# Moving the late modulation's weight loads to GpSimd's queue and the early FFN loads to the sync engine's

## The chip, the cores and the metric

The kernel runs on the 8 cores of one Trainium2 chip. Every core executes the same program on its own 64 of the 512 tokens; no core talks to another. The metric is the device time of one execution in microseconds, that of the slowest core. All the data is float32, and nearly all the weights are read whole by each core.

## The reference

One decoder layer over 512 tokens of width 1024. The function, cut to what matters here:

```python
mod = jax.nn.silu(c) @ w_ada[l] + b_ada[l]                # 6 rows of 1024, out of a 1024 x 6144 matrix
sh_m, sc_m, gt_m, sh_f, sc_f, gt_f = jnp.split(mod, 6, axis=-1)
h = rmsnorm(x, g_mix[l]) * (1.0 + sc_m[:, None]) + sh_m[:, None]
proj = h @ w_in[l]                                        # queries, keys, values of both head groups
o_a = moba_attention(qa, ka, heads_a(va), tab_a)
k_cmp = rmsnorm(compress(kv_heads(kc), ...), ...)         # and v_cmp: the compressed branch
o_b = nsa_attention(qb, k_cmp, v_cmp, k_s, v_s, k_w, v_w, gates, tab_b)
x = x + gt_m[:, None] * (concat(o_a, o_b) @ w_out[l])
h = rmsnorm(x, g_ffn[l]) * (1.0 + sc_f[:, None]) + sh_f[:, None]
gate, up = jnp.split(h @ w_gu[l], 2, axis=-1)
x = x + gt_f[:, None] * ((jax.nn.silu(gate) * up) @ w_down[l])
```

Two of the six modulation rows (`sc_m`, `sh_m`) are needed at the very start. The other four (`gt_m`, `sc_f`, `sh_f`, `gt_f`) are the **late modulation**.

## The kernel before

**Stages.** TensorE runs through five stages in an order written by hand: phase 1 (8 steps over the inner dimension: keys of the first head group and the inputs of the compressed branch, for all 512 tokens, each product in three passes of float32r halves), phase 2 (8 steps: keys and values of the second group, with the queries in between), phase 3 (8 steps: values of the first group, with the compression's first layer in between), attention over 12 score tiles, and the FFN (24 gate/up blocks, then 11 down blocks). Each engine has one program, and they meet at semaphores.

**What is loaded, and where to.** A load waits until its slot is free.
- `main`, 4 slots of 1 MB: the early modulation's weights `ada_e` (8 loads), `wq` (4), the compression's `w1` (4, shown as `w_dram` in the profile), the output projection `wo` (4), then FFN blocks. `mainw(j)` of the sync engine (SP) issues them and waits for `s_used`, which TensorE raises after each block of `main` that it has used up.
- The key and value weights `wkv` (24 loads of 384 or 256 KB): `keyval(w)` of SP, which waits for `s_wlo`: VectorE's `w_low` (L732) has made the low half, as ScalarE's `w_high` (L485) has made the high one. TensorE needs both.
- The late modulation's weights `ada_l`: 32 halves of 128 x 1024 (512 KB, rows of 4 KB), `late(h)` of SP (L335). The first 8 have a slot each (`ring_a`, `VA`, `biasb`), the others take the 4 slots in `ring_a` in turn and wait for `s_lc`, the count of halves that VectorE has added into `acc_l` (L747, L750). VectorE does that at fixed places of its program: after step h+1 of phase 1 for h < 7, half 8 just ahead of `w_low` of phase 2's fifth weight, halves 9 and 10 ahead of the seventh's, and so on; halves 28 to 31 come just before the FFN.
- FFN blocks: a ring of 18 slots, in the order z (4), c (2), m (3), n (3), w (the 4 of `main`), a (2, in `ring_a`). z is free when phase 3's products are done (`s_pw`), c after the compression (`s_kc`), m and n when the values of each head group are multiplied (`s_pvA`, `s_pvB`), w when the output projection has used its block, a when the late halves are added. Blocks 0 to 8 (z, c, m) are issued by GpSimd (L458), all others by SP (`ffn`, L403 and L406).

**Who issues in what order.** SP issues its loads in one written order, so that a load whose slot is not free holds back all those behind it. GpSimd issues the relative-position bias's round trip through DRAM (`bias_by_distance`, `near`), moves `kcE` to `Kst`, builds `R` out of it for the compression, and issues the first FFN blocks. ScalarE issues a few small loads. Semaphore names in the code: `s_used` is main_used, `s_wlo` w_lo, `s_lc` ada_l_added, `s_pw` w_used.

Of the kernel before, what the change touches and what calls it, by code (L numbers as in the profile page):

```python
# [76 lines left out]
def layer(nc, xT, xo, cols, shc, oneh, rel, off, gain, ada_e, ada_l, wkv1, wkv2, wq, w1, wo, gu0, gu1, dn,  # L77
# [5 lines left out]
    with ExitStack() as top:  # L83
# [3 lines left out]
        def sem(name):  # L87
            return top.enter_context(nc.semaphore(name))
# [123 lines left out]

        s_fp = [(sem(f"ffn{i}_in"), 16) for i in range(7)] + [(s_nin, 80), (s_kstin, 80)]
# [51 lines left out]
        def f_slot(f):  # L265
            kind, i = order_f[f % NS]
            return rings[kind][:, i, :]

        def f_sem(f):
            kind, i = order_f[f % NS]  # L270
            if f < 9:
                return s_fp[f]

            n = f // NS + (f % NS >= 9)
            if kind == "w":
                return s_m[i], 16 * (5 + n)
            return s_ex[kind][i], 16 * n
# [47 lines left out]
        def _(sp):  # L325
# [5 lines left out]
            def late(h):  # L331
                if h >= 8:

                    sp.wait_ge(s_lc, h - 7 if h < 12 else h - 3)
                sp.dma_start(late_slot(h), ada_l[h]).then_inc(late_sem(h)[0], 16)  # L335
                if h % KD == 5 and h < 3 * KD:
                    sp.wait_ge(s_lc, KD * (h // KD) + 1)
                    offset(h // KD + 1)

# [13 lines left out]

            def offset(v):
                sp.dma_start(offs[0:1, :], off[v:v + 1, :]).then_inc(s_off, 16)
# [8 lines left out]
            for kk in range(2, 4):  # L364
                mainw(kk)
                keyval(kk)
            late(0)
            for kk in range(4, KD):
                mainw(kk)
                late(kk - 3)  # L370
                keyval(kk)
            for h in range(5, 8):
                late(h)
            for j in range(4):
                mainw(I_Q + j)
                keyval(KD + 2 * j)
                keyval(KD + 2 * j + 1)
                late(8 + j)
            for j in range(4):
                mainw(I_C + j)  # L380
                late(12 + j)
                keyval(2 * KD + j)
            for j in range(4):
                late(16 + j)
                keyval(2 * KD + 4 + j)
            for j in range(4):
                mainw(I_O + j)
                late(20 + j)
            for h in range(24, 28):
                late(h)  # L390

            def ffn(f):
                kind, i = order_f[f % NS]
                if f >= NS:
                    sp.wait_ge(s_fu, f - NS + 1)
                elif kind == "n":
                    sp.wait_ge(s_pvB, 1)
                elif kind == "w":
                    sp.wait_ge(s_used, I_O + 1 + i)
                else:  # L400
                    sp.wait_ge(s_lc, 30 + 2 * i)
                if f < N_F - 1:
# [5 lines left out]
            for h in range(28, 32):  # L408
                late(h)
            for f in range(9, N_F):  # L410
                ffn(f)
# [4 lines left out]
        def _(pool):  # L416
# [13 lines left out]

            pool.wait_ge(s_bvs, 1)
            for c in range(4):
                pool.dma_start(bvd[:, c, 0:BVW - c, :], bvs[:, c:BVW, :]).then_inc(s_bvd, 16)

            pool.wait_ge(s_ev1, 2)
# [17 lines left out]
            for f in range(9):  # L453
                kind, i = order_f[f]
                if i == 0:

                    pool.wait_ge(*dict(z=(s_pw, N_KV), c=(s_kc, 1), m=(s_pvA, 1))[kind])
                pool.dma_start(f_slot(f)[:, 0:f_width(f)], f_src(f)).then_inc(f_sem(f)[0], 16)  # L458
# [977 lines left out]
```

## Time and profile before

| | |
|---|---|
| time of the two runs | 272.04 and 281.5 us, median 276.77 |
| the profiled execution | 270.86 us |
| its span on the slowest core (4) | 268.9 us; all cores 265.2 to 268.9 |
| mean granted TensorE clock | 0.979 (core 4), 0.972 to 0.986 (all) |
| TensorE, VectorE, ScalarE, GpSimd busy | 85%, 45%, 33%, 7% |
| moved by DMA on core 4 | 84.72 MB, 315 GB/s over the span |

The time of an execution is the span of its slowest core, from the first instruction to the last, and about 2 us around it. Busy shares are averages over the whole span. In the trace SPq is SP's queue (its instructions issue DMAs), DVE is VectorE, ACT ScalarE, POOL GpSimd, PE TensorE. DMA queue q1 carries what SP issues, q0 what GpSimd issues, q10 what ScalarE issues.

### The profile page before, as it was taken

The numbers are of one execution on the slowest core, as the hardware profiler recorded it, in microseconds if no ns is written. First come the engines' busy times: TensorE is split into PE (matmuls) and PEld (weight loads), VectorE is DVE, ScalarE is ACT, GpSimd is POOL, SyncE is SP. The second block draws the span as 40 slices with busy tenths as digits, with TensorE's granted clock in tenths as the row PEclk, the third lists the DMA queues.
The fourth block names the chain that finished last, engine by engine and source line by source line (L and its number), as shares of the span: only waits on it lengthen the run. The fifth ranks groups of instructions, "written<-read, shape, count | busy, mean of one in ns | idle before, by whom it ended". The sixth has DMA issues, their size and how long they took to land.

```text
span 268.9 us, 3327 instructions; the slowest of 8 cores (265.2 to 268.9 us)
## 1 busy us (share of the span) xinstructions
PE 229.5 (85%) x1280; PEld 135.5 (50%) x1280; DVE 121.2 (45%) x223; ACT 87.7 (33%) x174; POOL 20.0 (7%) x34
## 2 busy tenths in 40 slices
PE   3188989999999999899999977983999999577653
PEld 1066767668654687566785653431333334244332
DVE  0635287759463848348757879407401010100002
ACT  5513222323741186556337536333000000000000
POOL 5003000000407001000004020000000000000000
PEclk9999999999999999999999999998699999889999
DMA  7999999999999999988999999999999999999991
GB/s 159 311 327 340 310 339 335 338 310 317 324 297 365 313 336 318 337 298 257 278 326 322 336 336 336 341 335 347 336 347 324 310 350 337 347 336 345 352 282 46
DMA packets 18511, 84.72 MB, mean 315 GB/s; under 512 B 2443, under 2 KB 3116, under 8 KB 12608
## 3 DMA queue, kind: packets, MB, share of 16 engines
q1 hardware_dynamic: 15864, 72.76, 82.4%
q0 software_dynamic: 1808, 10.83, 12.0%
q10 hardware_dynamic: 824, 0.92, 1.2%
q8 instruction: 10, 0.16, 0.2%
q14 instruction: 5, 0.04, 0.0%
HBM read 83.64 MB, written 0.33 MB: 312 GB/s over the span
## 4 chain that ended last, share of the span: by engine, by line
PE 40%; DMA 40%; DVE 7%; ACT 5%; SPq 5%; issue 3%; DVEq 0%
PE ps L1035 16%; DMA main<-dn_dram 12%; DMA ringc<-gu_dram 10%; DMA ring_a<-ada_l_dram 9%; DMA KTb<-wkv_dram 8%; PE ps L1300 5%; PE ps L1046 3%; PE ps L1177 3%; PE ps L1230 3%; PE ps L1107 1%; PE ps L1134 1%; DVE acc_l L750 1%; PE ps L1116 1%; PE ps L1320 1%; SPq L352 1%
## 5 line engine op out<-in xcount | busy, mean ns | idle before, releaser
L1035 PE MATMUL ps<-whi,hhi 128*128 128x512 f32 x96 | 40.4, 421 | 1.2 <-ACT VB L587 1.2
L1035 PE MATMUL ps<-wlo,hhi 128*128 128x512 f32 x96 | 37.9, 395 | 0.0
L1035 PE MATMUL ps<-whi,hlo 128*128 128x512 f32 x96 | 37.9, 394 | 0.0
L750 DVE SCALAR_TENSOR_TENSOR acc_l<-ring_a,silc,acc_l 128x1024 f32<-128x1024 f32 x24 | 30.7, 1280 | 3.5 <-DMA ring_a<-ada_l_dram 2.8
L732 DVE TENSOR_TENSOR wlo<-wraw,whi 128x512 fp32r<-128x512 f32 (+1 forms) x20 | 16.7, 834 | 18.1 <-ACT whi L485 18.1
L1035 PEld LDWEIGHTS ps<-whi,hhi 128*128 128x128 f32 x96 | 18.3, 191 | 12.0 <-issue 6.1
L485 ACT ACTIVATE whi<-wraw 128x512 fp32r<-128x512 f32 (+1 forms) x20 | 14.2, 712 | 28.8 <-PE ps L1035 16.3
L1035 PEld LDWEIGHTS ps<-whi,hlo 128*128 128x128 f32 x96 | 18.3, 190 | 4.2
L1035 PEld LDWEIGHTS ps<-wlo,hhi 128*128 128x128 f32 x96 | 18.4, 191 | 3.2
L974 DVE TENSOR_TENSOR actn<-ps,sil 128x512 f32<-128x512 f32 (+1 forms) x3 | 1.9, 647 | 38.9 <-ACT sil L678 38.9
L1300 PE MATMUL ps<-ringz,xof 128*64 128x512 f32 (+1 forms) x64 | 15.3, 634 | 0.7 <-ACT xof L671 0.7
L981 DVE TENSOR_TENSOR h<-ps,mod 128x256 f32<-128x256 f32 x2 | 0.8, 420 | 31.8 <-PE ps L1320 31.8
L1320 PE MATMUL ps<-main,actT 128*64 128x256 f32 x64 | 7.8, 385 | 5.0 <-DMA main<-dn_dram 5.0
L630 ACT ACTIVATE PT<-ps 128x512 f32<-128x512 f32 x12 | 7.1, 597 | 15.0 <-PE ps L1116 15.0
L678 ACT ACTIVATE sil<-ps 128x512 f32<-128x512 f32 (+1 forms) x3 | 1.7, 562 | 31.0 <-PE ps L1300 31.0
L496 ACT ACTIVATE hhi<-buf,sh 128x512 fp32r<-128x512 f32 x8 | 5.8, 725 | 17.0 <-DVE buf L722 17.0
L996 PE MATMUL ps<-main,silc 128*32 128x256 f32 x128 | 10.3, 446 | 1.2 <-DVE sh L714 1.2
L1116 PE MATMUL ps<-shp,L 128*128 128x128 f32 x48 | 7.4, 281 | 4.4 <-DVE L L910 3.4
L1116 PEld LDWEIGHTS ps<-shp,L 128*128 128x128 f32 x48 | 5.3, 141 | 11.6 <-DVE L L910 7.3
L1300 PEld LDWEIGHTS ps<-ringz,xof 128*64 128x64 f32 x64 | 5.0, 158 | 9.8 <-issue 8.7
L1320 PE MATMUL ps<-ringm,actT 128*64 128x256 f32 x48 | 7.3, 468 | 2.8 <-DMA ringm<-dn_dram 2.8
L681 ACT ACTIVATE actT<-ps 128x512 f32<-128x512 f32 (+1 forms) x3 | 1.7, 562 | 21.9 <-PE ps L1286 21.9
(185 smaller groups left out, 369.3 us busy)
## 6 DMA issues: line engine op xcount, KB each, us to landing
ring_a<-ada_l_dram SPq DMA_DIRECT2D x28, 512.0 KB, 17.1
main<-ada_e_dram SPq DMA_DIRECT2D x8, 1024.0 KB, 18.3
main<-wq_dram SPq DMA_DIRECT2D x4, 1024.0 KB, 22.9
main<-w_dram SPq DMA_DIRECT2D x4, 1024.0 KB, 19.4
main<-wo_dram SPq DMA_DIRECT2D x4, 1024.0 KB, 10.0
ringz<-gu_dram POOLq DMA_DIRECT2D x4, 1024.0 KB, 17.8
main<-gu_dram SPq DMA_DIRECT2D x4, 1024.0 KB, 26.1
main<-dn_dram SPq DMA_DIRECT2D x4, 1024.0 KB, 33.3
```

Source lines behind the costliest of these rows:

```text
L485: nc.scalar.activation(split(0, w), raw_slot(w), ACT.Copy).then_inc(s_whi, 1)
L630: nc.scalar.activation(PT[:, t % 8, :], T_BANK[t % 2][:, :], ACT.Copy).then_inc(s_PTe, 1)
L732: TT(split(1, w), raw_slot(w), split(0, w).bitcast(F32), ALU.subtract).then_inc(s_wlo, 1)
L750: ins = STT(acc_l[:, :], w_, s_, acc_l[:, :], ALU.mult, ALU.add)
L996: mm = MM(MISC[q:q + 32, 256:512], view(silc[:, k:k + 1], [[0, 32]]), main[:, main_slot(e), 256 * k:256 * k + 256], start=(k < 4), stop=(k ...
L1035: mm = MM(bank[:, :], H[h][:, kk, P * t:P * t + P], split(p, w)[:, c0:c0 + 512], start=(kk == 0 and i == 0), stop=(kk == KD - 1 and i == 2))
L1046: mm = MM(Q_BANK[64 * a:64 * a + 64, :], ho[:, kk, :], main[:, main_slot(I_Q + j), c:c + HALF], start=(kk == 0), stop=(kk == KD - 1))
L1116: mm = nc.tensor.transpose(T_BANK[t % 2][:, P * j:P * j + P], L[:, t % 4, P * j:P * j + P], ident)
L1177: mm = MM(MISC[64 * kv:64 * kv + 64, 0:256], R[:, kv, c, :, :].rearrange("p g n -> p (g n)"), main[:, main_slot(I_C + j), 512 * c4 + 256 * ...
L1230: mm = MM(O_BANK[64 * a:64 * a + 64, :], mixT[:, kk, :], main[:, main_slot(j), c:c + HALF], start=(kk == 0), stop=(kk == KD - 1))
L1300: mm = MM(ps[1 + 2 * (s % 2) + b][64 * a:64 * a + 64, 0:w], h2T[:, kk, :], f_slot(f)[:, c:c + w], start=(kk == 0), stop=(kk == KD - 1))
L1320: mm = MM(Y_BANK[b][64 * a:64 * a + 64, 0:256], actT[:, i, :], f_slot(f)[:, c:c + 256], start=(i == 0), stop=(i == N_HID - 1))
```

## The change

All 32 halves of the late modulation are issued by GpSimd. Halves 1 to 7 now wait for `s_used` (half h until block h-1 of the early modulation is used). Half 0 is issued right after GpSimd's memsets; halves 1 to 7 come behind the bias's stores; 8 to 10 behind the `Kst` moves and the first `near` loads; 11 to 13 behind the building of `R`; 14 to 31 behind the second `near` loads. SP issues everything else, in the same order as before without the halves, and FFN blocks 0 to 8 with the waits that GpSimd had for them. The small `offs` loads (a row of `b_ada`) stay with SP, each with its wait for the first half of the row before. The compute engines' programs do not change; the FFN blocks' semaphores are renamed.

```diff
@@ f_sem
             kind, i = order_f[f % NS]
-            if f < 9:
-                return s_fp[f]
-
-            n = f // NS + (f % NS >= 9)
+            n = f // NS + 1
@@ the sync engine
-            def late(h):
-                if h >= 8:
-
-                    sp.wait_ge(s_lc, h - 7 if h < 12 else h - 3)
-                sp.dma_start(late_slot(h), ada_l[h]).then_inc(late_sem(h)[0], 16)
-                if h % KD == 5 and h < 3 * KD:
-                    sp.wait_ge(s_lc, KD * (h // KD) + 1)
-                    offset(h // KD + 1)
...
             for j in range(4):
                 mainw(I_C + j)
-                late(12 + j)
+                if j == 2:
+                    next_offset(2)
                 keyval(2 * KD + j)
             for j in range(4):
-                late(16 + j)
                 keyval(2 * KD + 4 + j)
             for j in range(4):
                 mainw(I_O + j)
-                late(20 + j)
-            for h in range(24, 28):
-                late(h)
+                if j == 2:
+                    next_offset(3)
...
-                elif kind == "n":
-                    sp.wait_ge(s_pvB, 1)
...
+                elif i == 0:
+                    sp.wait_ge(*dict(z=(s_pw, N_KV), c=(s_kc, 1), m=(s_pvA, 1), n=(s_pvB, 1))[kind])
...
-            for h in range(28, 32):
-                late(h)
-            for f in range(9, N_F):
+            for f in range(N_F):
                 ffn(f)
@@ GpSimd
+            def late(h):
+                if h >= 8:
+
+                    pool.wait_ge(s_lc, h - 7 if h < 12 else h - 3)
+                elif h:
+
+                    pool.wait_ge(s_used, h)
+                pool.dma_start(late_slot(h), ada_l[h]).then_inc(late_sem(h)[0], 16)
+
+            late(0)
             pool.wait_ge(s_bvs, 1)
...
+            for h in range(1, 8):
+                late(h)
             pool.wait_ge(s_ev1, 2)
...
             near_in(0)
+            for h in range(8, 11):
+                late(h)
             pool.wait_ge(s_kstin, 64)
...
+            for h in range(11, 14):
+                late(h)
 
             pool.wait_ge(s_bias, 1)
             near_in(1)
-
-
-            for f in range(9):
...
+            for h in range(14, 32):
+                late(h)
```

SP's queue from the last `w1` load to the first FFN loads, before. `ring_a<-ada_l_dram` is a late half, `wraw<-wkv_dram` a load of phase 3's weights, `main<-wo_dram` the output projection:

```order
L352 DMA main<-w_dram 128x2048
L335 DMA ring_a<-ada_l_dram 128x1024
L346 DMA wraw<-wkv_dram 128x512
L335 DMA ring_a<-ada_l_dram 128x1024
L346 DMA wraw<-wkv_dram 128x512
L335 DMA ring_a<-ada_l_dram 128x1024
L346 DMA wraw<-wkv_dram 128x512
L335 DMA ring_a<-ada_l_dram 128x1024
L346 DMA wraw<-wkv_dram 128x512
L335 DMA ring_a<-ada_l_dram 128x1024
L346 DMA wraw<-wkv_dram 128x512
L352 DMA main<-wo_dram 128x2048
```

The same stretch of SP's queue in the changed kernel, up to the first FFN blocks:

```order
L338 DMA main<-w_dram 128x2048 [waits main_used]
L332 DMA wraw<-wkv_dram 128x512 [waits w_lo] x5
L338 DMA main<-wo_dram 128x2048 [waits main_used] x3
L346 DMA offs<-off_dram 1x1024 [waits ada_l_added]
L338 DMA main<-wo_dram 128x2048 [waits main_used]
L389 DMA ringz<-gu_dram 128x2048 [waits w_used]
L389 DMA ringz<-gu_dram 128x2048 x3
```

The halves are gone from between the loads, and with them SP's waits for VectorE's sums, but for those of the small `offs` loads.

GpSimd's queue in the changed kernel, from its last memset on. `Kst`, `near` and `R` stand in this order in both; before, the FFN blocks z, c and m stood where the last row is:

```order
L422 DMA ring_a<-ada_l_dram 128x1024
L427 DMA bias_by_distance<-KTa 4x1024 [waits bv_sbuf]
...
L422 DMA ring_a<-ada_l_dram 128x1024 [waits main_used] x3
L422 DMA VA<-ada_l_dram 128x1024 [waits main_used] x2
L422 DMA biasb<-ada_l_dram 128x1024 [waits main_used] x2
L434 DMA Kst<-kcE 64x528 [waits p1_evac]
...
L422 DMA ring_a<-ada_l_dram 128x1024 [waits ada_l_added] x3
L445 ISA
L445 TENSOR_TENSOR R<-Kst,par 128x16x32 [waits kcv_moved]
L445 TENSOR_TENSOR R<-Kst,par 128x16x32 x3
L422 DMA ring_a<-ada_l_dram 128x1024 [waits ada_l_added] x3
L410 DMA near<-bias_by_distance 64x1x768 [waits bias_done]
L410 DMA near<-bias_by_distance 64x1x768
L422 DMA ring_a<-ada_l_dram 128x1024 [waits ada_l_added] x18
```

The halves moved in between GpSimd's own work, and so behind its waits (p1_evac, kcv_moved, bias_done).

## Rows read from the trace of the kernel before

**Rows 1.** The page: DMA share and GB/s in 40 slices of the span.

```profile
DMA  7999999999999999988999999999999999999991
GB/s 159 311 327 340 310 339 335 338 310 317 324 297 365 313 336 318 337 298 257 278 326 322 336 336 336 341 335 347 336 347 324 310 350 337 347 336 345 352 282 46
```

**Rows 2.** Stretches of core 4; last three columns: TensorE's clock, DMA share, GB/s.

```profile
56.00:112.00 56.00, 53.81 (x291) 37.32 (x289) 34.87 (x50) 27.15 (x60) 9.47 (x12) 1.00 1.00 323
112.00:144.00 32.00, 32.00 (x172) 22.37 (x170) 20.00 (x35) 17.20 (x29) 3.04 (x6) 1.00 0.93 295
144.00:260.00 116.00, 96.42 (x539) 44.05 (x538) 35.10 (x79) 24.29 (x54) 1.74 (x4) 0.96 1.00 336
```

**Rows 3.** The chain that ended last, its end: start, us, what.

```profile
200.64 27.50 DMA ringc<-gu_dram
228.14 32.99 DMA main<-dn_dram
...
261.17 3.27 PE ps L1320 x28
```

**Rows 4.** Stretch 112 to 144 us on core 1, same columns.

```profile
112.00:144.00 32.00, 32.00 (x176) 22.37 (x170) 19.95 (x34) 16.93 (x27) 2.76 (x6) 1.00 0.89 279
```

**Rows 5.** SP's own waits: us in total, times, longest.

```profile
SPq L335 <- DVE acc_l L750: 59.8, 17, 8.7
...
SPq L352 <- PE ps L1177: 0.5, 1, 0.5
```

**Rows 6.** The timeline of SP's queue: start, us, line, load.

```profile
106.09 0.61 SPq L346 DMA_DIRECT2D wraw<-wkv_dram  x1
115.40 0.33 SPq L335 DMA_DIRECT2D ring_a<-ada_l_dram  x1
...
121.47 0.42 SPq L352 DMA_DIRECT2D main<-wo_dram  x1
...
127.09 0.43 SPq L352 DMA_DIRECT2D main<-wo_dram  x1
```

**Rows 7.** TensorE's timeline: phase 3's second block of w1.

```profile
115.08 1.95 PE L1177 MATMUL ps<-main,R 128*64 128x256 f32 x16
```

**Rows 8.** Issue to landing of the late half issued at 119.6 us.

```profile
DMA to landing us min/median/max: 5.4/5.4/5.4
```

**Rows 9.** Issue to landing of the late half issued at 43.6 us (half 7).

```profile
DMA to landing us min/median/max: 20.0/20.0/20.0
```

**Rows 10.** GpSimd's timeline: the first FFN blocks.

```profile
140.96 2.15 POOL L458 DMA_DIRECT2D ringz<-gu_dram  x4 [38.47 <-PE ps L1035]
```

**Rows 11.** Issue to landing of the `wo` load issued at 130.8 us.

```profile
DMA to landing us min/median/max: 14.6/14.6/14.6
```

**Rows 12.** Queues from 144 to 188 us: packets, MB, time share.

```profile
q0 software_dynamic: 1283, 9.40, 62.0%
q1 hardware_dynamic: 1361, 5.23, 35.8%
```

**Rows 13.** Timelines of VectorE and TensorE in phase 1; brackets: idle before, ended by.

```profile
34.38 1.28 DVE L747 SCALAR_TENSOR_TENSOR acc_l<-ring_a,silc,offs 128x1024 f32<-128x1024 f32 x1 [3.40 <-DMA ring_a<-ada_l_dram]
```

**Rows 14.** The same, TensorE: blocks 3 and 7 of the early modulation.

```profile
36.00 1.07 PE L996 MATMUL ps<-main,silc 128*32 128x256 f32 x16 [0.73 <-DVE sh L714]
...
59.32 1.07 PE L996 MATMUL ps<-main,silc 128*32 128x256 f32 x16
```

**Rows 15.** ScalarE's timeline: phase 2's first weight.

```profile
67.97 0.63 ACT L485 ACTIVATE whi<-KTb 128x512 fp32r<-128x512 f32 x1 [2.86 <-DMA KTb<-wkv_dram]
```

**Rows 16.** Issue to landing of the two `near` loads issued at 72.1 and 72.6 us.

```profile
DMA to landing us min/median/max: 9.5/10.2/10.8
```

**Rows 17.** VectorE's timeline: half 8, and halves 9 and 10.

```profile
79.99 1.28 DVE L747 SCALAR_TENSOR_TENSOR acc_l<-ring_a,silc,offs 128x1024 f32<-128x1024 f32 x1
...
90.46 2.67 DVE L750 SCALAR_TENSOR_TENSOR acc_l<-ring_a,silc,acc_l 128x1024 f32<-128x1024 f32 x2
```

**Rows 18.** TensorE's timeline: phase 2's seventh weight.

```profile
99.27 0.48 PE L1035 MATMUL ps<-whi,hhi 128*128 128x512 f32 x1
```

More of the change, by code:

```diff
@@ L211, in layer @@
         s_nin, s_bias = sem("near_in"), sem("bias_done")
-        s_fp = [(sem(f"ffn{i}_in"), 16) for i in range(7)] + [(s_nin, 80), (s_kstin, 80)]
         s_out, s_last = sem("out_done"), sem("last_in")
@@ L352, in mainw, with next_offset @@
                 sp.dma_start(main[:, main_slot(j), :], src).then_inc(s_m[main_slot(j)], 16)
+            def next_offset(v):
+                sp.wait_ge(s_lc, KD * (v - 1) + 1)
+                offset(v)
             def offset(v):
@@ L363, in _ @@
             offset(0)
-            for kk in range(2, 4):
+            for kk in range(2, KD):
                 mainw(kk)
                 keyval(kk)
[L367 to L372, printed above, removed]
-                late(h)
             for j in range(4):
                 mainw(I_Q + j)
+                if j == 0:
+                    next_offset(1)
                 keyval(KD + 2 * j)
                 keyval(KD + 2 * j + 1)
-                late(8 + j)
             for j in range(4):
                 mainw(I_C + j)
-                late(12 + j)
+                if j == 2:
+                    next_offset(2)
                 keyval(2 * KD + j)
             for j in range(4):
-                late(16 + j)
                 keyval(2 * KD + 4 + j)
@@ L395, in ffn @@
                     sp.wait_ge(s_fu, f - NS + 1)
-                elif kind == "n":
-                    sp.wait_ge(s_pvB, 1)
                 elif kind == "w":
                     sp.wait_ge(s_used, I_O + 1 + i)
-                else:
+                elif kind == "a":
                     sp.wait_ge(s_lc, 30 + 2 * i)
+                elif i == 0:
+                    sp.wait_ge(*dict(z=(s_pw, N_KV), c=(s_kc, 1), m=(s_pvA, 1), n=(s_pvB, 1))[kind])
                 if f < N_F - 1:
@@ L406, in ffn @@
                         sp.dma_start(f_slot(f)[:, D * i:D * i + D], f_src(f)[:, D * i:D * i + D]).then_inc(s_, 16)
-            for h in range(28, 32):
-                late(h)
-            for f in range(9, N_F):
+            for f in range(N_F):
                 ffn(f)
@@ L447, in _ @@
                     nc.gpsimd.tensor_tensor(R[:, kv, :, g, :], win, pe_, ALU.add).then_inc(s_R, 1)
+            for h in range(11, 14):
+                late(h)
             pool.wait_ge(s_bias, 1)
             near_in(1)
-            for f in range(9):
[L454 to L458, printed above, removed]
+            for h in range(14, 32):
+                late(h)
         @block.scalar
```

## The prediction

> **What bounds the kernel now.** I read the slices first. DMA is busy in 9 tenths of every slice but the first, two near 115 to 130 us and the last [rows 1], while TensorE is busy 85% on average. By stretches: from 144 to 260 us the DMA share is 1.00 at 336 GB/s, and so it is from 56 to 112 us at 323 GB/s; from 112 to 144 us it is 0.93 at 295 GB/s [rows 2]. The reader should see that after 144 us the time is bytes over rate. The chain agrees: its last 60 us are two transfers, an FFN block issued at 200.64 us and one issued at 228.14 us that takes 32.99 us to land, and only 3.3 us of matmuls behind it [rows 3]. In those 60 us TensorE takes each block as it lands. An edit that moves no byte can therefore shorten the kernel only by filling time in which the DMA engines stand idle, and lengthen it only by making such time.
>
> There is one hole of that kind, 112 to 144 us. Its size: on core 4, 32 us x (1 - 295/336) = 3.9 us; on core 1, 32 x (1 - 279/336) = 5.4 us [rows 2, 4]. Where does it come from? SP's own waits: L335, the late halves, waited for VectorE's sums 59.8 us in 17 waits, while the `wo` loads waited only 0.5 us for the matmuls that free their slots [rows 5]. SP issued nothing between 106.7 and 115.4 us, and the load that ended the silence is a late half; the second `wo` load went out at 127.09 us [rows 6], but the block that held its slot was used up at 115.08 + 1.95 = 117.03 us [rows 7]. So SP held it back by 10 us, since it stood behind two halves. Meanwhile the DMA queue ran empty: a half issued at 119.6 us landed in 5.4 us, where a load took 20.0 us in phase 1 [rows 8, 9].
>
> **The change part by part.** *SP without the halves (the gain).* SP now issues phase 3's last two weights when w_low frees their slots (before 106 us, in TensorE's order) and the first three `wo` loads about 112, 117 and 122 us (each w1 block's end, 4.9 us apart [rows 7] and the steps around it). Against before, SP has then issued two blocks more by 122 us: 2.1 MB at 336 GB/s is 6.2 us more in the queue, above the 3.9 us of the hole. The halves on GpSimd's queue keep the waits on s_lc that they had, so they come no later than before once GpSimd is past its own work. From 130.8 us on both kernels have issued the same. The hole should fill nearly whole: at most 3.9 us on core 4 (5.4 on core 1, which is 1.1 us shorter), and at least 0. I take 3.0 us, nearer to the upper end: a queue that is just refilled is not at full rate at once, which is what the 0.93 share of that stretch includes.
>
> *Does it last?* Between the last `wo` load and the FFN's z blocks SP now waits for `s_pw`, as GpSimd did (140.96 us [rows 10]). The `wo` load issued at 130.8 us took 14.6 us [rows 11], to 145.4; with 3.9 us of the hole recovered it lands near 141.5 us, and three late halves issued from 134 to 140 us, 1.5 MB or 4.7 us, stand beside it. So some 5.5 us of work is left when z is issued, and the DMA engines don't run dry. Later stages have more in the queue (33 us in the FFN [rows 3]). The saved time reaches the end.
>
> *Who shares with whom.* Two queues with work share the engines: from 144 to 188 us GpSimd's (rows of 8 KB) moved 9.40 MB, SP's (the halves' rows of 4 KB) 5.23 MB in as many packets, 1283 against 1361 [rows 12]. So packets alternate, and a half beside `main` blocks gets about a third, beside phase 1's mix of 8 KB and 3 KB rows some 40%. A half no longer queues 20 us behind SP's loads; it overtakes them.
>
> *Phase 1.* Gain: VectorE stood 3.40 us for half 0 [rows 13], which now lands by 10 us. TensorE lost only 0.73 us by it [rows 14]. Loss: half 0 shares the start with `xs` and the first blocks, 0.52 MB at 336 GB/s = 1.6 us on the startup chain. Then the overtaking: SP's FIFO landed half 7, the last of the set of 8 `main` blocks, 8 weights and 8 halves, at 43.6 + 20.0 = 63.6 us [rows 9]. The set's bytes are the same, so it is complete at about the same time, but now the SP loads are its last: the eighth weight at 63.6, block 7 of `main` a weight (1.2 us) before it, 62.4 us. TensorE used that block at 59.32 us [rows 14]. Hence up to 3.1 us of wait, in which the 0.9 us from the start is contained. Of it ScalarE's wait of 2.86 us for phase 2's first weight [rows 15], which lands at its old time, hides about one. Net: TensorE some 2 us late from phase 2 on (0 to 3.5). On the end this costs nothing while the DMA engines have work: the cover is the 5.5 us at 141 us. If that cover were gone, it would cost its 2 us.
>
> *Phase 2.* Halves 8, 9 and 10, which SP issued during phase 1, now go out about 75 us, behind Kst and `near`, whose loads took 9.5 and 10.8 us [rows 16]: near landed at 83.4 us and so lands near 84 now. Behind it a half each 3 to 4.5 us: 87, 91, 94.5 us. VectorE added half 8 at 79.99 us, and halves 9 and 10 from 90.46 to 93.13 us [rows 17]. TensorE used the weight behind them at 99.27 us [rows 18]. The 7 us by which half 8 is late VectorE makes up in its idle time (it is busy 34.9 of 56 us here [rows 2]); with half 10 at 94.5 us it is some 3 us later at a point that has about 5 us of slack: 0 on TensorE, bounds 0 and 3 us. Halves 11 to 13 wait for `R`, at 87 us, and land in time the same way.
>
> *GpSimd's queue itself.* Its FFN issues took 2.15 us for four, 0.54 each [rows 10]; 32 halves are 17 us on an engine that is 93% idle. The Trainium skill, SBUF — State Buffer, section "SBUF: two separate sides" (the "DVE blocks DMA" trap), warns against just this step: a DMA issued by GpSimd needs GpSimd to write descriptors, and a VectorE instruction in a two-port mode locks it out until it ends. The four issues above took no longer than 0.54 us each, next to a stretch in which VectorE is busy 20.0 of 32 us [rows 2]; so the sum takes no delay for it. By the page an issue could slip by one VectorE instruction, 1.3 us for a half's sum; three halves in a row, 4 us late, would nearly use up the slack worked out above, and I count it as one more way into the slower case below, 2 of its 15 parts.
>
> *SP's `offs` waits.* The two that are left in the middle wait for halves 8 and 16; the sum of half 16 was made by 127 us before, since half 20, which needs it too, went out ahead of the second `wo` load [rows 6]; so the fourth `wo` load is not held much. Zero, up to 1 us, hidden by the queue. Removed semaphores: nothing.
>
> Sum: 270.86 us (profiled execution) - 3.0 = 267.9 us. The two timed runs are 272.04 and 281.5 us, their median 276.77; the lower is 1.2 us above the profiled one, while the upper stands 4% away from both, which nothing in this trace explains. I centre between the two that agree: 271.45 - 3.0 = **268.5 us**. Its own range is 266 to 270.5.
>
> **The rivals.**
> *Given back (24%).* The hole is filled but opens again where TensorE is late. If TensorE is d us late from phase 1 and 2, z is issued at 141 + d; from d = 5.5 us on the engines run dry and each further us is lost; or the hole was in part not SP's (cores of a pair may share what is to be had: core 1 at 279 while core 4 had 295). Gain 0 to 1: 270 to 272, say 271 us.
> *Faster by more (16%).* From 56 to 112 us SP's queue alone gave 323 GB/s, from 144 on 336 [rows 2]. If a second queue full of 4 KB rows lifts the first stretch to the second's rate, 56 x (1 - 323/336) = 2.2 us more, and with the whole hole 6.1: 265.3 us. For it: the short rows (2 KB) of `wkv` are in the first stretch. Against it: the later rate is the same with one queue or two (slices of 324 to 352 on both sides of 188 us [rows 1]).
> *Slower (15%): the halves gate TensorE.* VectorE takes each half in order, ahead of a w_low that TensorE needs, and now halves 8 to 13 stand behind Kst, near and `R` on one queue. If that queue gets less than its packets' share, 75 GB/s instead of 120 to 200, each of the six halves takes 7 us: 84 + 21 = 105 us for half 10, TensorE's 99.27 us step [rows 18] 7 us late, half 13 at 126 us, 20 us after its place. The cover is 5.5 us and the hole 3.9, so it is slower than before from 9.4 us on: 20 - 9.4 = 10 us, about 281 us; a milder case, 13 us late, gives 275. For it: a queue of small rows there took 9.5 us for 0.2 MB. Against it: that was a round trip with Kst ahead of it, and packets alternate evenly [rows 12].
>
> **How the numbers follow.** Forecast 45%, given back 24%, faster by more 16%, slower 15%. A measurement of this kernel can tell about 2% from no change, 5.4 us. Faster by over 2% (under 266) takes most of the third case and the edge of the first: 17%. Slower by over 2% is the milder and the full last case: 13%. The rest, 70%, is within 2%. The range, 264 to 277 us, takes in the first three cases and the milder half of the last.
>
> **What would show it.** Right: 112 to 144 us at 325 GB/s or more with a share near 1.00; the second `wo` load issued near 118 us; last FFN block landed near 260 us where it was near 264; TensorE's block 7 of phase 1 waiting for DMA about 62 us; halves landing within 10 us of issue. Wrong: a new hole at 140 us, idle VectorE before halves 8 to 13 with idle TensorE behind it, or a lower GB/s in the stretches that were full.

## The result and the profile after

The changed kernel takes 270.13 us in the median, the one before 271.28 us beside it; the ratio is 0.9954, 95% interval 0.9942 to 0.9965: 1.2 us faster. The forecast was 3.0 us faster. The profiled execution took 270.75 us (before 270.86), with a span of 268.8 us on core 4, so this one pair of traces holds less of the gain than the timed runs do; below, three traces of the changed kernel and two of the kernel before are read together. Some executions of either kernel run several per cent longer with a lower granted clock on one half of the chip or both, and the ratios leave these out.

The slices of the page first, DMA share and GB/s, as in [rows 1]:

```profile
DMA  6999999999999999999999999999999999999961
GB/s 161 297 340 334 305 349 318 337 322 324 325 290 366 312 328 337 326 333 338 320 291 296 322 329 327 353 333 345 327 345 340 324 345 337 333 340 349 340 230 39
```

The two weak slices between 121 and 134 us (257 and 278 GB/s) are gone: 333 and 338 stand there. But two others have come behind them, 291 and 296, at 134 to 148 us. The stretches of core 4 say the same; the last three columns are TensorE's clock, the DMA share and GB/s, and the first three rows answer to [rows 2]:

```profile
56.00:112.00 56.00, 53.86 (x288) 37.56 (x288) 33.98 (x50) 27.57 (x60) 14.96 (x23) 1.00 1.01 324
112.00:144.00 32.00, 31.95 (x176) 22.39 (x172) 18.14 (x30) 16.30 (x26) 3.71 (x7) 1.00 0.97 314
112.00:136.00 24.00, 24.00 (x141) 16.66 (x138) 15.22 (x26) 11.85 (x19) 3.18 (x6) 1.00 0.99 331
136.00:148.00 12.00, 10.49 (x47) 7.00 (x45) 6.61 (x15) 7.21 (x14) 1.06 (x2) 1.00 0.94 289
144.00:260.00 116.00, 95.75 (x540) 43.77 (x540) 36.69 (x84) 25.20 (x56) 3.71 (x7) 0.96 1.00 336
148.00:188.00 40.00, 31.58 (x180) 17.15 (x179) 25.56 (x68) 17.20 (x42) 3.18 (x6) 0.99 1.00 335
```

The kernel before, core 4, at the three cuts that [rows 2] doesn't have:

```profile
112.00:136.00 24.00, 24.00 (x138) 16.92 (x137) 16.09 (x27) 11.85 (x19) 0.00 (x0) 1.00 0.90 289
136.00:148.00 12.00, 11.36 (x58) 8.10 (x57) 7.81 (x19) 7.97 (x16) 3.19 (x6) 1.00 1.00 321
148.00:188.00 40.00, 30.95 (x169) 15.87 (x169) 25.53 (x63) 17.64 (x42) 1.58 (x3) 0.97 1.00 339
```

So the hole ended at 136 us, not at 144: up to there the rate rises from 289 to 331 GB/s, behind it it falls from 321 to 289, and from 148 to 188 us from 339 to 335. Why it rises, SP's queue shows (start, us, what), which answers to [rows 6]:

```profile
112.90 10.01 SPq L338 DMA_DIRECT2D main<-wo_dram  x3
129.03 0.24 SPq L346 DMA_DIRECT2D offs<-off_dram  x1
129.32 0.35 SPq L338 DMA_DIRECT2D main<-wo_dram  x1
141.38 1.99 SPq L389 DMA_DIRECT2D ringz<-gu_dram  x4
143.42 1.14 SPq L389 DMA_DIRECT2D ringc<-gu_dram  x2
```

Three `wo` loads are out by 122.9 us (112.90 + 10.01), where before the second went out at 127.09 us. Why it falls again, GpSimd's and VectorE's timelines show. The first two rows are halves 20 and 24, which use one slot; the third is VectorE's sum of half 20; in brackets the idle time ahead and what ended it:

```profile
129.30 0.53 POOL L422 DMA_DIRECT2D ring_a<-ada_l_dram  x1 [6.56 <-DVE acc_l L741]
...
140.99 0.53 POOL L422 DMA_DIRECT2D ring_a<-ada_l_dram  x1 [5.32 <-DVE acc_l L744]
139.41 1.28 DVE L744 SCALAR_TENSOR_TENSOR acc_l<-ring_a,silc,acc_l 128x1024 f32<-128x1024 f32 x1 [3.20 <-DMA ring_a<-ada_l_dram]
```

Half 20, issue to landing, after:

```profile
DMA to landing us min/median/max: 10.1/10.1/10.1
```

In the kernel before half 20 found a DMA queue that had nearly run empty. Its issue by SP, its landing time, and VectorE's sum of it:

```profile
126.72 0.33 SPq L335 DMA_DIRECT2D ring_a<-ada_l_dram  x1
DMA to landing us min/median/max: 5.5/5.5/5.5
135.44 1.28 DVE L750 SCALAR_TENSOR_TENSOR acc_l<-ring_a,silc,acc_l 128x1024 f32<-128x1024 f32 x1
```

With the hole filled this half takes 10.1 us to land instead of 5.5. VectorE, which had not waited for it, waits 3.2 us and adds it 4.0 us later, so half 24 goes out at 140.99 instead of 136.7 us. SP can't fill in, since the z blocks wait for phase 3's end: they went out at 141.38 us (140.96 before [rows 10]). That is the hole of 136 to 148 us.

The longer landing is not the whole of the 4.0 us, since half 20 also went out 2.6 us later (129.30 against 126.72 us). It waits for the sum of half 16, and on this core VectorE's program was late by then, because a key/value weight had landed later. ScalarE's step on that weight, after and then before:

```profile
119.36 0.63 ACT L479 ACTIVATE whi<-wraw 128x512 fp32r<-128x512 f32 x1 [6.44 <-DMA wraw<-wkv_dram]
117.04 0.63 ACT L485 ACTIVATE whi<-wraw 128x512 fp32r<-128x512 f32 x1 [4.24 <-DMA wraw<-wkv_dram]
```

So 2.6 us of later issue and 4.6 us of longer landing, less the 3.2 us that half 20 had to spare before, make the 4.0 us. Core 4 is one of the later ones. Over all cores of the traces (16 before, 24 after) half 20 went out at 126.2 us before and at 127.5 after, took 4.7 us (3.5 to 7.2) and 10.1 us (9.2 to 11.4) to land, and half 24 went out at 136.3 and at 139.2 us.

The end of the chain, answering to [rows 3]:

```profile
224.51 33.09 DMA main<-dn_dram
257.64 6.68 PE ps L1314 x44
```

The two chains end on different blocks (before the fourth down block in `main`, here the third), so 224.51 against 228.14 us is no measure of the gain. The last two down blocks are the two in `ring_a`. Their issues and times to landing, after and then before:

```profile
L392 SPq DMA_DIRECT2D ring_a<-dn_dram x2: 2468/2480/2492, 230.7 to 233.2; - x2
DMA to landing us min/median/max: 29.3/29.9/30.6
L406 SPq DMA_DIRECT2D ring_a<-dn_dram x2: 2103/2250/2396, 231.9 to 234.0; - x2
DMA to landing us min/median/max: 29.7/30.1/30.6
```

The last load lands at 262.6 us, where it landed at 263.7 before. Over all cores it is 260.6 us against 261.9.

### The profile page after: what moved, and what is told of

It is laid out like the page before. It is cut to its first block, busy times and chain, and to the rows that moved or that the text cites. A ratio compares the mean times of both kernels' runs of the same rounds, so it can differ in the third digit from the quotient of the medians.

```text
span 268.8 us, 3327 instructions; the slowest of 8 cores (266.4 to 268.8 us)
## 1 busy us (share of the span) xinstructions
PE 229.0 (85%) x1280; PEld 135.3 (50%) x1280; DVE 120.5 (45%) x223; ACT 88.1 (33%) x174; POOL 32.1 (12%) x57
## 4 chain that ended last, share of the span: by engine, by line
PE 44%; DMA 39%; DVE 10%; ACT 3%; issue 3%; SPq 1%; DVEq 0%
PE ps L1294 13%; DMA main<-dn_dram 12%; DMA wraw<-wkv_dram 10%; PE ps L1029 9%; DMA main<-ada_e_dram 9%; DMA ring_a<-ada_l_dram 5%; DMA xs<-xT_dram 4%; PE ps L1040 3%; PE ps L1050 3%; PE ps L1224 3%; PE ps L1314 2%; PE ps L990 2%; DVE acc_l L744 2%; PE ps L1101 1%; PE ps L1128 1%
## 5 line engine op out<-in xcount | busy, mean ns | idle before, releaser
L422 POOL DMA_DIRECT2D ring_a<-ada_l_dram x28 | 15.2, 550 | 74.2 <-DVE acc_l L744 48.7
L726 DVE TENSOR_TENSOR wlo<-wraw,whi 128x512 fp32r<-128x512 f32 (+1 forms) x20 | 15.9, 793 | 12.0 <-ACT whi L479 12.0
L1314 PE MATMUL ps<-main,actT 128*64 128x256 f32 x64 | 9.3, 448 | 3.8 <-DMA main<-dn_dram 3.8
L1314 PEld LDWEIGHTS ps<-main,actT 128*64 128x64 f32 x64 | 5.0, 158 | 8.1 <-DMA main<-dn_dram 5.7
```

Of the source, the lines that this page charges most:

```text
L422: pool.dma_start(late_slot(h), ada_l[h]).then_inc(late_sem(h)[0], 16)
L726: TT(split(1, w), raw_slot(w), split(0, w).bitcast(F32), ALU.subtract).then_inc(s_wlo, 1)
L1314: mm = MM(Y_BANK[b][64 * a:64 * a + 64, 0:256], actT[:, i, :], f_slot(f)[:, c:c + 256], start=(i == 0), stop=(i == N_HID - 1))
```

## The experiments

Every ratio below is to the kernel before, run on the same chip beside it, with its 95% interval. GB/s of a stretch are means of the eight cores' rows. The letters in the expectations stand for the theories as the texts state them.

### The state of the two kernels again

`before_again` and `after_again` are the two kernels, unchanged; `after_third` is a third profile and timing of the changed one.

> The kernel before, unchanged, for its profile on this chip: GB/s by stretch beside those of the runs here. All theories: the hole from 112 to 144 us at about 300 GB/s, as in the first profile.

> The changed kernel, unchanged, beside its variant c_first on one chip. All theories: about 0.9955 of before.

> The changed kernel once more, beside the next two. Theory A (SP no longer holds the loads of 112 to 136 us back; part of that is lost again at 136 to 188 us): ratio 0.993 to 0.996, 7.9 to 8.0 MB moved on each core from 112 to 136 us where the kernel before moves 7.1. If the gain belonged to one chip and not to the kernel, the ratio would lie above 0.998.

Measured: `after_again` 0.9931 [0.9914, 0.9948], `after_third` 0.9949 [0.9925, 0.9974]. `before_again` took 270.08 us in its one execution and shows the hole as the first profile does. The gain is the kernel's, not a chip's: 0.5 to 0.7% three times over, the first measurement included.

### Which halves make it

`pool16` leaves halves 0 to 15 in SP's order as before and gives 16 to 31 to GpSimd; `early_only` is its counterpart, 0 to 15 on GpSimd and 16 to 31 in SP's order (with the FFN's first nine blocks on GpSimd, as before).

```diff
# pool16 (from the changed kernel)
@@ SP: late(0..15) stand between the loads as before
@@ GpSimd
-            for h in range(14, 32):
+            for h in range(16, 32):
                 late(h)
# early_only (from the changed kernel)
@@ SP
             for j in range(4):
+                late2(16 + j)
                 keyval(2 * KD + 4 + j)
             for j in range(4):
                 mainw(I_O + j)
+                late2(20 + j)
...
@@ GpSimd
-            for h in range(14, 32):
+            for h in range(14, 16):
                 late(h)
+            (FFN blocks 0 to 8)
```

> Only halves 16 to 31 are GpSimd's; halves 0 to 15 are issued by SP in the order of the kernel before; all FFN blocks by SP. Phases 1 and 2 run as before, so TensorE isn't late. Theory A: the hole is filled from 112 us on and the one at 140 us is as large as TensorE's and the halves' times make it: 0.993 to 0.996. Theory B: half of the halves are on the slower queue, so half of the rate loss is gone: 0.992 to 0.994. Theory C: TensorE 1 to 2 us earlier at the attention, 0.989 to 0.992.

> Halves 0 to 15 issued by SP as before, 16 to 31 by GpSimd, the whole FFN by SP. Theory A: the late halves alone make the gain, so within 0.2% of the changed kernel beside it. Rival (the early halves count too, by relieving SP in phases 1 and 2, or by costing rate there): 0.3% or more away from it, on one side or the other.

> The counterpart: halves 0 to 15 issued by GpSimd as in the changed kernel, 16 to 31 by SP between its loads and the FFN's first nine blocks by GpSimd as before. Theory A: the hole of 112 to 144 us is back (about 300 GB/s, 7.1 MB from 112 to 136 us) and the ratio to the kernel before is 0.998 to 1.004. Rival (the early halves make the gain): 0.995, like the changed kernel.

Measured: `pool16` 0.9949 [0.9927, 0.9971] on one chip and 0.9972 [0.9949, 0.9995] on another; `early_only` 0.9993 [0.9963, 1.0022], beside `after_third`'s 0.9949. Core 4 of `early_only`, 112 to 136 us: the hole is back (306.0 GB/s over the eight cores, where the kernel before has 297 and the changed one 333).

```profile
112.00:136.00 24.00, 24.00 (x135) 16.10 (x134) 15.11 (x26) 14.06 (x27) 0.00 (x0) 1.00 0.81 269
```

Its SP timeline names the reason, as in [rows 6]: the second `wo` load stands behind half 20 and goes out at 128.06 us.

```profile
120.13 0.43 SPq L342 DMA_DIRECT2D main<-wo_dram  x1
127.69 0.33 SPq L375 DMA_DIRECT2D ring_a<-ada_l_dram  x1
128.06 0.43 SPq L342 DMA_DIRECT2D main<-wo_dram  x1
```

So most of the filled hole comes with the late halves. That they alone make the whole gain isn't shown: `pool16_again`'s interval reaches from 0.9949 to 0.9995, and it was expected within 0.2% of the changed kernel and came 0.23% from it.

### Is it GpSimd's queue that costs?

`act16` is `pool16` with halves 16 to 31 issued by ScalarE, whose DMAs go by another queue. It doesn't touch the rest.

```diff
+            def late(h):
+                act.wait_ge(s_lc, h - 3)
+                act.dma_start(late_slot(h), ada_l[h]).then_inc(late_sem(h)[0], 16)
...
             for t in range(4):
                 phase2_out(t)
+            late(16)
+            late(17)
```

> As pool16, but halves 16 to 31 are issued by ScalarE's queue (its descriptors are made by hardware), at places of its program where VectorE's sum has just been made. Theory A: as pool16 within 0.001, or somewhat better if halves land sooner and so free VectorE and their slots sooner. Theory B (GpSimd's queue is what is slow): 0.988 to 0.990, clearly faster than pool16. A cost of its own: some 0.4 us of ScalarE for each issue, 16 of them, where ScalarE is idle most of the time.

Measured: 0.9963 [0.9936, 0.9991] beside `pool16`'s 0.9949 [0.9927, 0.9971]. Its half 20 on core 4, issued by ScalarE at 131.66 us, and behind it that of `pool16`, issued by GpSimd at 130.14 us:

```profile
DMA to landing us min/median/max: 9.7/9.7/9.7
```

```profile
DMA to landing us min/median/max: 10.2/10.2/10.2
```

The two issuing engines make no difference here that can be measured. `act16` had to come at 0.988 to 0.990 if GpSimd as the issuer were what costs, and its interval ends at 0.9936; a smaller cost, of up to a third of a per cent, isn't excluded. What the half shares in both is that it lands beside a full queue of loads.

### The start

`half0_later` puts half 0 behind the bias's stores, so that it doesn't compete with the first loads.

```diff
-            late(0)
             pool.wait_ge(s_bvs, 1)
...
-            for h in range(1, 8):
+            for h in range(8):
                 late(h)
```

> The changed kernel, but half 0 is issued behind the bias's stores (about 23 us), so that it doesn't share the start with xs and the first block. TensorE starts phase 1 about 1 us earlier. Theories A and B: nothing at the end, 0.9955 of before within 0.001. Theory C: about 1 us off, 0.992.

Measured: 0.9946 [0.9923, 0.9969], like `pool16` beside it; the changed kernel itself wasn't run beside it, and came at 0.9931 to 0.9954 elsewhere. The start is worth nothing that shows.

### The second hole

z waits for phase 3's end (141.4 us) and c for an earlier point (it went out at 135.92 us on core 4 of `c_first_again`), so `c_first` puts the two c blocks ahead of z in SP's queue, to fill 136 to 148 us. `before_c` does the same to the kernel before.

```diff
-        order_f = [... (("z", 4), ("c", 2), ("m", 3), ...
+        order_f = [... (("c", 2), ("z", 4), ("m", 3), ...
```

> The changed kernel, but the FFN ring's order begins with the two blocks of c and then the four of z, so that SP's next load behind wo waits for the compression (about 135 us) and not for the end of phase 3 (about 141 us). Theory A (the second half of the hole came back as a new one from 136 to 144 us, since SP has nothing to issue until phase 3 ends): the new hole is filled, 1.2 to 1.7 us off the changed kernel, 0.989 to 0.991 of before. Theory B (the missing gain is a lower rate while GpSimd's queue carries the halves): no change against the changed kernel, 0.9955 of before. Theory C (TensorE's lateness reaches the end): no change, 0.9955.

> c_first once more, now on the same chip as the changed kernel. Theory A (only the hole at 140 us counts): 1 to 1.5 us below the changed kernel, 0.990 to 0.991 of before. Theory D (TensorE's start of the FFN reaches the end where its granted clock is low in the FFN, and c first makes the halves and so the attention later): as the changed kernel or above it, 0.995 to 1.000, if this chip's cores show a clock near 0.8 there.

> The kernel before, with nothing changed but the order of the FFN ring (c first, then z), as in c_first; GpSimd issues c when the compression is done. Before has some 9 us of loads queued at 135 to 141 us. Theory A (c first was worth 1 to 1.5 us only because the changed kernel had run out of loads there): 1.000 within 0.002. If c first were good by itself, whatever the queue holds: 0.995.

Measured: `c_first` 0.9909 [0.9878, 0.994], the lowest ratio of all and ahead of `pool16` beside it; but `c_first_again`, on another chip and beside `after_again` (0.9931 [0.9914, 0.9948]), 0.9951 [0.9932, 0.9971]. So it isn't shown to be faster than the changed kernel. Four of `c_first_again`'s cores ran the FFN at a granted clock of 0.79 to 0.81, none of `c_first`'s below 0.93, which fits theory D (more of it below); but its last load landed no sooner than that of `after_again` either (260.4 against 259.8 us), so why the two chips differ stays open. `before_c` is slower than before: 1.0072 [1.0043, 1.01]. Core 4 of `c_first_again`, 136 to 148 us, and its half issued at 135.31 us:

```profile
136.00:148.00 12.00, 10.20 (x45) 6.99 (x44) 6.01 (x15) 6.58 (x13) 1.06 (x2) 1.00 0.99 324
```

```profile
DMA to landing us min/median/max: 18.0/18.0/18.0
```

On this core the rate is 324 GB/s where the first trace of the changed kernel had 289, and the halves pay for it: 18.0 us to land. But `after_again`, beside it, had 328 on the same core without the edit, and over the eight cores the two are alike: 315 GB/s with c first, 314 without. The second hole differs much from core to core (279 to 343 GB/s in `after_again`), and the edit didn't close it. In `before_c`, where c goes out on GpSimd's queue and the halves stand behind the `wo` loads on SP's, a half issued at 133.3 us took 25.4 us on core 6 and VectorE waited for it, and the n blocks, which wait for the attention's last slots, went out at 188.30 us instead of 177.07. VectorE's wait and the stretch behind it:

```profile
158.79 1.28 DVE L750 SCALAR_TENSOR_TENSOR acc_l<-ring_a,silc,acc_l 128x1024 f32<-128x1024 f32 x1 [4.83 <-DMA ring_a<-ada_l_dram]
148.00:188.00 40.00, 29.95 (x149) 17.27 (x149) 22.60 (x58) 15.09 (x34) 1.56 (x3) 0.87 0.98 331
```

FFN blocks issued early have no one waiting for them; a half has. Filling idle DMA time with loads that nobody needs yet can take it from those on which the next issues hang.

### The FFN's move alone

`all_sp` leaves all halves with SP, and moves only the FFN blocks z, c and m from GpSimd to SP. `pool16_c` is `pool16` with c first.

```diff
# all_sp (from the kernel before)
@@ SP
+            for f in range(6):
+                ffn(f)
+            late(26)
+            late(27)
+            for f in range(6, 9):
+                ffn(f)
             for h in range(28, 32):
                 late(h)
```

> One part alone: the halves stay in SP's order as before (so that the wo loads are held back), and only FFN blocks z, c and m move from GpSimd to SP, at their places between the halves. Theory A: nothing, 1.000 within 0.002, since the hole from 112 us stays and the engines are busy from 144 us on. If the gain came from the FFN blocks leaving GpSimd's queue: 0.995.

> pool16 with c first: halves 0 to 15 on SP as before, 16 to 31 on GpSimd, c's two blocks ahead of z's. Theory A: the hole at 140 us is filled here too, 1.2 to 1.7 us off pool16, 0.989 to 0.991 of before. If TensorE's lateness from phase 1 counted after all, it would be below c_first: 0.987.

Measured: `all_sp` 1.0044 [1.0005, 1.0084], `pool16_c` 0.998 [0.9958, 1.0003]. With one queue for everything the last halves stand behind six FFN blocks; on core 4 of `all_sp` the n blocks went out at 183.52 us:

```profile
183.52 1.49 SPq L400 DMA_DIRECT2D ringn<-gu_dram  x3
```

The FFN's move by itself brings nothing; the gain needs the halves off SP's queue.

### Is TensorE's lateness the missing part?

In the changed kernel TensorE began the FFN on core 4 at 189.37 us, 1.95 us later than before (187.42); over all cores of the traces it is 188.5 us against 188.3. `start2` and `start5` delay that in the kernel before, by 3 and by 8 idle additions on VectorE right ahead of the FFN's input; no byte and no other order changes.

```diff
             dve.wait_ge(s_xo, 16)
+            for i in range(8):        # start2: 3
+                TT(pad[i], xof[:, :], xof[:, :], ALU.add)
```

> The kernel before, with three extra VectorE additions of 128 x 512 ahead of the FFN's first step (their results are never read): TensorE starts the FFN 2.1 us later, nothing else changes. Theory A (the loads set the end, 20 us of them are queued there): 1.000 within 0.002. Theory D (where a core's granted clock is near 0.8 through the FFN, TensorE sets the end, and its start counts): up to 2.1 us on such cores, 1.002 to 1.007 of before.

> The same with eight extra additions, 5.5 us later. Theory A: 1.000 to 1.003. Theory D: 1.008 to 1.020, and in the profile a longer tail (last load's landing to the end) than 5.2 us on the cores of low clock.

`after_shift` and `c_first_shift` go at the wait itself: VectorE adds halves 22 and 23 one score tile later than in the changed kernel, so that it waits less for them.

```diff
-                if t in (0, 2):
+                if t in (1, 3):
...
-                if t == 4:
+                if t == 5:
```

> The changed kernel, but VectorE adds halves 22 and 23 one score tile later each (behind tiles 1 and 3 instead of 0 and 2), and TensorE's sum over them and its copy follow one tile later. These are the halves for which VectorE waited 2 to 5.6 us in the changed kernel's attention. Theory D: VectorE no longer waits there, TensorE starts the FFN 1 to 2 us earlier, 0.990 to 0.993 of before (0.001 to 0.003 below the changed kernel on the same chip). Theory A: no change against the changed kernel, 0.993 to 0.996.

> c_first with the same shift. It has the hole at 140 us filled and VectorE's waits in the attention removed, so both of what theory D holds for the missing gain: 0.986 to 0.990 of before. Theory A: as c_first, 0.991.

Measured: `start2` 1.0006 [0.9985, 1.0027], `start5` 1.0026 [0.9979, 1.0073], `after_shift` 0.9987 [0.9968, 1.0006], `c_first_shift` 1.0027 [0.9999, 1.0055]. 2 us of lateness cost nothing that shows, and the changed kernel has less than that in the mean, so this isn't the bulk of what is missing.

5 us cost very different amounts, which the ratio of `start5` hides. Of the six executions that it takes, the two in which every core had a mean granted clock of 0.959 or more took 269.11 and 269.61 us, and the four in which some cores had 0.91 to 0.93 took 272.04 to 273.07. The kernel before, beside it and with such cores in nearly all of its executions, took 270.84 in the median. So lateness isn't free where the clock is low. `all_sp` has two cores that began the FFN at the same time, within 0.7 us, in one execution, and whose last blocks landed at the same time (261.7 us). Core 4, TensorE's first FFN matmuls, its clock in the FFN, and the end of its chain:

```profile
193.92 6.61 PE L1296 MATMUL ps<-ringz,xof 128*64 128x512 f32 x18 [0.69 <-ACT xof L667]
188.00:262.00 74.00, 64.42 (x385) 28.25 (x387) 10.39 (x17) 6.42 (x13) 0.00 (x0) 0.95 0.98 333
226.92 32.22 DMA main<-dn_dram
259.19 3.27 PE ps L1316 x28
```

Core 2, the same, with the middle of its FFN in two rows more:

```profile
193.22 7.23 PE L1296 MATMUL ps<-ringz,xof 128*64 128x512 f32 x22 [0.69 <-ACT xof L667]
188.00:262.00 74.00, 70.50 (x357) 29.92 (x359) 9.65 (x15) 6.42 (x13) 0.00 (x0) 0.81 0.97 332
204.00:233.00 29.00, 29.00 (x118) 9.46 (x116) 1.38 (x2) 1.79 (x3) 0.00 (x0) 0.81 1.00 339
233.00:262.00 29.00, 29.00 (x195) 15.82 (x193) 1.16 (x2) 1.58 (x3) 0.00 (x0) 0.81 0.93 323
242.89 8.40 PE ps L1316 x64
251.84 14.36 PE ps L1316 x108
```

Core 4 ended at 266.9 us, behind a transfer; core 2 at 270.6 us, behind matmuls alone. At a granted clock of 0.81, which lies between the two levels of 1.2 and 2.4 GHz, the same work fills TensorE without a gap from 204 to 262 us, and then its start sets the end. At 0.95 six us of lateness (against 187.42 us in the kernel before) vanished.

The other traces say the same. Means over the cores of a trace with a granted clock of 0.78 to 0.83 in the FFN, in the order of their start:

| trace (cores) | FFN begins, us | last landing to end, us |
|---|---|---|
| `after_again` (4) | 187.4 | 5.9 |
| `after_third` (8) | 188.4 | 6.2 |
| `after_shift` (6) | 189.9 | 6.9 |
| `c_first_again` (4) | 191.1 | 7.9 |
| `start5` (4) | 192.5 | 8.1 |

Cores at 0.91 and above show little of it: 5.3 us at 187.8 us in `after_again`, 5.3 at 192.6 in `c_first`, 5.7 at 194.3 in `start5`.

`after_shift` fits this. It was to bring the FFN's start forward and put it back, to 189.7 us from the 187.6 of `after_again`; its last load landed at 260.1 us, against 259.8, and from there to the end it took 6.6 us instead of 5.6. That this is the whole of what it lost isn't shown, since the two weren't run beside each other. Its core 0:

```profile
188.00:262.00 74.00, 73.01 (x381) 31.62 (x383) 8.17 (x10) 5.25 (x8) 0.00 (x0) 0.80 0.95 322
```

## Why the prediction was off

The sign held, and so did the first half of the mechanism: SP's queue without the halves fills the hole, 2.6 us of the "3.0 us" that was taken for it. What failed is the step after it, "Does it last?", with its end, "the DMA engines don't run dry ... The saved time reaches the end". Much of what the hole gave was lost again before the end. The account, in GB/s as means of the eight cores, over the two profiles of before and the three of after, a loss or gain being (difference x stretch) over 336 GB/s:

| stretch, us | before | after | worth |
|---|---|---|---|
| 30 to 56 | 333.0, 333.6 | 329.8, 332.4, 333.0 | -0.1 us |
| 56 to 112 | 325.1, 325.9 | 322.5, 327.2, 327.0 | 0 |
| 112 to 136 | 296.8, 296.6 | 333.5, 333.8, 332.9 | +2.6 us |
| 136 to 148 | 318.4, 322.4 | 307.0, 313.8, 311.4 | -0.3 us |
| 148 to 188 | 339.6, 344.4 | 335.4, 337.8, 336.9 | -0.6 us |
| 188 to the last landing | lands at 261.9 us | lands at 260.6 us | -0.3 us |
| last landing to end | 5.2, 5.3 us | 5.4, 5.6, 6.2 us | -0.5 us |

The sum is 0.8 us, which is by how much the mean core ends earlier in these traces (266.3 against 267.1 us); timed, on the slowest core, were 1.2, 1.9 and 1.4 us (0.46, 0.69 and 0.51% of 271 us). The row before the last is what the landing, 1.3 us earlier, leaves of the 1.6 us gained up to 188 us; what takes it isn't known. The last row is in the main no cost of the change: 12 of the 24 cores after, but only 2 of the 16 before, ran the FFN at a granted clock near 0.81. Among the others the last landing to the end takes 5.2 us before and 5.3 after. The account is read from profiles; of its rows only the large one was turned off and on (`early_only` 306.0 GB/s from 112 to 136 us, `pool16_again` 331.9).

- *"The hole should fill nearly whole."* It did where it was: the second `wo` load went out at 117.8 us, 118 predicted, and 2.6 us of the 3.0 came. What had been read as a hole up to 144 us was one up to 136; [rows 2] gives one number for both parts.
- *"Does it last? ... some 5.5 us of work is left when z is issued, and the DMA engines don't run dry."* This step failed. (Its own terms make 5.2 us, 4.7 for the three halves and 0.5 for the `wo` load.) It counted three halves as issued between 134 and 140 us, as before; on core 4 only one was, the next two at 140.99 and 144.6 us. Before they could be issued then because half 20 had landed in 5.5 us, and it did so because the queue was empty. The filled queue makes it 10.1 us, and each half is issued only when the one four ahead of it is added. The prediction had the number (a half "landed in 5.4 us" [rows 8]), used it as the mark of the hole, and didn't ask who lived on it; among its signs of being right it even expects halves to land "within 10 us". The statement that the halves "come no later than before" failed with it: half 20 was issued 2.6 us later on core 4, 1.3 us in the mean. The new hole is shown, but it is small, 0.3 us in the mean (1.1 us on core 4).
- *148 to 188 us.* "The saved time reaches the end" took for granted that later stages keep their rate, and 0.6 us were lost at a share of 1.00. That is more than the new hole, and its cause is open. The rate is lower at the same share in most kernels with the late halves on a second queue in this stretch (333.4 in `pool16_again`) and not in `early_only` (342.0). But `c_first_again` had its halves there too, and 341.5. What in the mix of queues or in the order of the loads does it wasn't isolated.
- *The signs.* Both signs of being wrong that the prediction named for this came: "a new hole at 140 us" and "a lower GB/s in the stretches that were full".
- *TensorE late, "on the end this costs nothing".* TensorE's wait for block 7 came at 60.8 us and took 0.8 us, of the up to 3.1 us that were worked out. VectorE waited 6.9 us for half 8, to 86.6 us where 87 was predicted, and TensorE was 0.7 us late at phase 3's second `w1` block (115.77 against 115.08 us), so this stayed within what was told. At the FFN TensorE was 1.95 us late on core 4, but only 0.2 us in the mean of the cores. On core 4 most of it came with the second hole: VectorE stood for half 21 until 143.03 us, ahead of its first score tile, which it had begun at 142.00 us before. The cover that was named, 5.5 us at 141 us, was the wrong one: what covers TensorE is its slack in the FFN, six us and more at a granted clock of 0.95 and next to none at 0.81.
- *The rivals.* "Given back" (271 us, gain 0 to 1) is nearest to what happened, by its name and nearly by its size; but the reopening came from the halves, landing and issued later, and TensorE was not the 5.5 us late that this rival asks for. "Slower: the halves gate TensorE" and "faster by more" didn't come: 56 to 112 us kept its rate.
- *GpSimd's queue.* The prediction counted 0.54 us an issue. Its 28 into `ring_a` took 0.53 us in the median and 0.68 at most (row below), and from 148 to 188 us VectorE was busy 25.6 of 40 us meanwhile. The Trainium skill, SBUF — State Buffer, section "SBUF: two separate sides", lets such an issue slip by a VectorE instruction in a two-port mode. No issue in this trace slipped by the 1.3 us that the prediction took from it: the longest is 0.15 us over the median. Whether any of VectorE's instructions here ran in such a mode isn't shown.

```profile
L422 POOL DMA_DIRECT2D ring_a<-ada_l_dram x28: 530/530/676, 4.0 to 173.4; - x28
```

## What to carry to other kernels

A queue in which a load stands behind a wait for somebody else's slot makes a hole downstream; give loads with another releaser a queue of their own, and look first at what else is waiting there. But before the hole is priced, ask which transfers were quick because of it: a load whose issue hangs on the landing of one of those comes later when they have no slack, and a chain of slots (land, add, issue) can turn that into the next hole. Cut the windows at the hole's real edges, and price the work on both sides of it apart. Then follow the saved time to the end stretch by stretch and over all cores: here one core showed the new hole at four times its mean size, and more was lost in a later stretch that looked full all the time.

## What the runs showed of the hardware

- In some executions the cores of a pair or of a whole die ran the FFN at a granted clock of 0.78 to 0.83 where others had 0.91 and more (all eight of `after_third` were at 0.79 to 0.83). TensorE then works some 72 of 74 us there instead of some 63, and the DMA-bound end becomes one that TensorE shares: 5.7 to 7.6 us from the last landing to the end on the cores of `after_third`, 5.1 to 5.4 us on the cores at 0.95 and above in the traces of the two kernels. Why an execution gets the lower clock stays open.
- At that lower clock the end moves with TensorE's start (5.9 us of it at 187.4, 8.1 us at 192.5), at 0.91 and above hardly (5.3 us at 187.8, 5.7 at 194.3).
- A half of 0.5 MB took 5.5 us beside a nearly empty queue (3.5 to 7.2 us over 16 cores), 10 us on a queue of its own beside a full one, whether GpSimd (10.2 us) or ScalarE (9.7 us) issued it, and up to 25.4 us in line behind FFN blocks.
- A busy share of 1.00 is no constant rate: from 148 to 188 us, as means of eight cores, the kernels' traces have it at 333.4 GB/s (`pool16_again`) as well as at 342.0 (`early_only`), on the same chip.
